# An encoder block with two attention branches: who turns mixer B's values to token-major order

**Profiler page.** How to read it: one execution, slowest core, us unless ns; L and a number is a source line. 1 busy time by engine, 2 the same in 40 slices (tenths; PEclk the granted TensorE clock), 3 DMA queues, 4 the chain that set the end, 5 groups by cost and what they waited for, 6 DMA issues and landing times.

```text
span 1163.9 us, 17990 instructions; the slowest of 8 cores (1159.9 to 1163.9 us)
## 1 busy us (share of the span) xinstructions
PE 1125.6 (97%) x5996; PEld 558.1 (48%) x5996; DVE 640.3 (55%) x1028; ACT 517.4 (44%) x914; POOL 81.3 (7%) x166
## 2 busy tenths in 40 slices
PE   3899999999999999999999999999999999999996
PEld 2668544444444545554554454444444444444443
DVE  4779878888886665664755655521222212122155
ACT  4664788888886544544543543411111111112232
POOL 1000100000000000000000000011111101010000
PEclk9899999999999999999999999999999999999998
DMA  7982721122232324333333320255666645449533
GB/s 199 237 266 37 122 42 29 27 37 37 37 73 37 55 37 71 57 55 55 56 55 53 61 48 1 57 97 92 113 100 109 103 72 83 72 93 244 130 145 144
DMA packets 28761, 100.15 MB, mean 86 GB/s; under 512 B 3168, under 2 KB 7280, under 8 KB 25600
## 3 DMA queue, kind: packets, MB, share of 16 engines
q0 software_dynamic: 20400, 63.34, 33.0%
q1 hardware_dynamic: 8272, 35.67, 9.0%
HBM read 153.87 MB, written 8.39 MB: 139 GB/s over the span
## 4 chain that ended last, share of the span: by engine, by line
PE 91%; DMA 5%; DVE 1%; issue 1%; ACT 1%; ACTq 0%; DVEq 0%; POOLq 0%; SPq 0%
PE pb L244 91%; DMA s_wsl<-w_in 2%; DVE s_gain L244 1%; DMA s_ybT<-xt 1%; DMA s_hT<-xt 1%; DMA s_yaT<-xt 1%; DMA s_arena<-xt 1%; ACT s_arena L244 0%; DVE s_arena L244 0%; ACT s_gain L244 0%; DVE s_yaT L244 0%; ACT s_wsl L244 0%; ACT s_stat L244 0%; ACTq L1524 0%; ACT s_rs L244 0%
## 5 line engine op out<-in xcount | busy, mean ns | idle before, releaser
L244 PE MATMUL pb<-s_hT,s_wsl 128*128 128x512 bf16 (+2 forms) x3584 | 747.6, 362 | 3.2 <-DVE s_hT L244 1.9
L244 PEld LDWEIGHTS pb<-s_hT,s_wsl 128*128 128x128 bf16 x3584 | 340.4, 98 | 360.3 <-issue 6.8
L244 ACT ACTIVATE s_arena<-pb 128x512 bf16<-128x512 f32 (+3 forms) x480 | 266.7, 574 | 251.6 <-PE pb L244 193.0
L244 DVE TENSOR_TENSOR s_arena<-pb,s_arena 128x512 f32<-128x512 f32 x96 | 72.3, 753 | 262.0 <-PE pb L244 256.8
L244 ACT ACTIVATE s_arena<-pb,s_mb 128x512 f32<-128x512 f32 x64 | 43.8, 687 | 245.3 <-PE pb L244 245.3
L244 PE MATMUL pb<-s_arena 128*128 128x512 bf16 (+3 forms) x704 | 136.3, 306 | 0.1
L244 DVE TENSOR_TENSOR s_arena<-s_arena 64x512 bf16<-64x512 f32 (+2 forms) x128 | 100.7, 787 | 18.5 <-ACT s_arena L244 11.9
L244 POOL DMA_DIRECT2D s_wsl<-w_in x92 | 49.1, 534 | 824.9 <-PE pb L244 745.1
L244 DVE TENSOR_TENSOR s_arena<-s_arena,s_rope 128x512 f32<-128x512 f32 (+3 forms) x136 | 89.9, 661 | 3.9
L244 PEld LDWEIGHTS pb<-s_arena 128*128 128x128 bf16 x704 | 59.1, 98 | 52.7 <-issue 0.4
L244 DVE TENSOR_TENSOR s_gain<-s_gain 128x512 f32<-128x512 f32 (+1 forms) x104 | 71.8, 691 | 19.0 <-ACT s_gain L244 8.7
(11 more groups left out here) (78 smaller groups left out, 668.6 us busy)
## 6 DMA issues: line engine op xcount, KB each, us to landing
s_wsl<-w_in POOLq DMA_DIRECT2D x92, 512.0 KB, 5.2
y<-s_arena SPq DMA_DIRECT2D x14, 512.0 KB, 2.7
s_yaT<-xt SPq DMA_DIRECT2D x6, 1024.0 KB, 9.7
s_arena<-xt SPq DMA_DIRECT2D x4, 1024.0 KB, 17.0
s_wsl<-wba POOLq DMA_DIRECT2D x16, 256.0 KB, 4.0
s_hT<-xr SPq DMA_DIRECT2D x4, 1024.0 KB, 16.2
s_hT<-wout POOLq DMA_DIRECT2D x8, 512.0 KB, 33.9
s_ybT<-xt SPq DMA_DIRECT2D x2, 1024.0 KB, 15.1
```

Source lines behind the costliest of these rows:

```text
L244: ins = getattr(engine, fn[0])(**fn[1])
```

**Old kernel.**

- time, median of 3 runs: 1165.56 us (1165.39 to 1167.42)
- profiled execution, its own time: 1165.73 us
- its span, slowest core: 1163.9 us (cores 1159.9 to 1163.9)
- TensorE busy: 1125.6 us (97%)
- VectorE busy: 640.3 us (55%)
- ScalarE busy: 517.4 us (44%)
- chain that ended last: PE 91%, DMA 5%

**Computes.**

```python
h = rms_norm(x, norm_gain[l])
proj = jnp.einsum('bsd,dc->bsc', h, w_in[l])
qa, ka, va, ga, qb, kb, vb, gb, za, zb = jnp.split(proj, split_at, axis=-1)
...
vb = vb.reshape(B, S, B_GROUPS, B_HEADS_PER_GROUP, HEAD_DIM)
for g, (window, dilation) in enumerate(B_PATTERNS):   # ((128, 1), (512, 4), (2048, 16))
    o_g, lse_g = dilated_band_attention(qb[:, :, g], kb[:, :, g], vb[:, :, g],
                                        dilation, window // (2 * dilation))
...
# in dilated_band_attention: scores, softmax over the band, then the sum over the keys
o = jnp.einsum('brnhqk,brnkhe->brnqhe', p.astype(v.dtype), vband)
...
merged = sigmoid(za + bias0) * pa + sigmoid(zb + bias1) * pb
x = rms_norm(x + jnp.einsum('bsd,de->bse', merged, w_out[l]), final_norm_gain)
```

**Patch.**

`trans` no longer issues transposes on TensorE, nor the VectorE copies that took them from PSUM to SBUF, and it takes no PSUM bank. Once the target buffer is free it issues one transposing DMA from `vTst` to `vtoks` on the SyncE queue, for all blocks of the step at once, and sets its flag as soon as that is issued in the order of the program. `Sched.dma` gets a parameter for it; its model of a transfer's time stays. Reader and writer keep their semaphores: `vtoks` is read, and `vTst` written again, only when the transfer has landed.

```diff
-    def dma(self, eng, out, in_, semname, reads=(), writes=()):
+    def dma(self, eng, out, in_, semname, reads=(), writes=(), turn=False):
...
-        fn = ("dma_start", dict(out=out, in_=in_))
+        fn = ("dma_start_transpose" if turn else "dma_start", dict(out=out, in_=in_))
...
             yield from ge(("vp", n), 1 + len(slices_of(GKTOK[g])))
-            for c0 in range(0, nch, 8):
-                cn = min(8, nch - c0)
-                b = yield from X.alloc("pj")
-                bank = pb[b][:].bitcast(BF16)
-                for c in range(cn):
-                    TR(bank[:, c * 128:(c + 1) * 128], vTst[:, (c0 + c) * 128:(c0 + c + 1) * 128], ["vTst"], [PS(b)],
-                       inc=(c == cn - 1))
-                yield
-                yield from X.until(partial(v_free, n))
-                CP(vtoks[n % 2][:, c0 * 128:(c0 + cn) * 128], bank[:, 0:cn * 128], [PS(b)], [("vtok", n % 2)])
-                X.free("pj", b)
-                yield
+            yield from X.until(partial(v_free, n))
+            S.dma("sp", vtoks[n % 2][:, 0:128 * nch].rearrange("p (c d) -> p c d", d=128), vTst[:, 0:128 * nch], "turn",
+                  reads=["vTst"], writes=[("vtok", n % 2)], turn=True)
             X.setf("trans", n + 1)
             yield
```

More of the change, by code:

```diff
@@ L125, in dma @@
         if self.cap is not None:
-            self.cap.append((eng, reads, writes, partial(self.dma, eng, out, in_, semname, reads, writes)))
+            self.cap.append((eng, reads, writes, partial(self.dma, eng, out, in_, semname, reads, writes, turn)))
             return None
-        fn = ("dma_start", dict(out=out, in_=in_))
+        fn = ("dma_start_transpose" if turn else "dma_start", dict(out=out, in_=in_))
         if semname not in self.dmasem:
```

**Effect.** New time over old: 0.9938, so faster.

| | before | after |
|---|---|---|
| time, median of 5 runs | 1166.33 us | 1159.87 us |
| ratio to before | | 0.9938 (0.9925 to 0.995) |
| profiled execution, its own time | 1165.73 us | 1160.58 us |
| its span, slowest core | 1163.9 us | 1159.0 us |
| all cores | 1159.9 to 1163.9 us | 1153.3 to 1159.0 us |

One of the five executions on each side fell into a slower state that the kernel before and the kernel after both show (1391.46 and 1244.5 us), and every ratio in this document leaves such executions out. The ratio is 7.2 us of 1166, with an interval from 5.8 to 8.7 us.

The account below looks back on a forecast made before the run. The prediction took TensorE to bound mixer B: 1165.6 - 8.4 us for the transposes = 1157.2, with a little added for the changed order: 1158 us. The range was 1154 to 1190 us.

Parts of the forecast that it names:

- TensorE bounds mixer B, so what leaves it shortens the end by its own length: Mixer B, 420 to 740 us: TensorE busy 320.00 of 320 us, so removed work shortens the end equally unless something new stops it.
- 148 transposes at 0.057 us are 8.4 us: Mixer B on TensorE: 9, 12 and 16 transposes for each of four heads go, about 0.057 us each, saving 8.4 us.
- The 0.8 us that the forecast added for the changed order: Whole kernel: a little added to 1157.2 us for the changed order, giving 1158 us.
- The copies and the PSUM banks are off the path: Mixer B: the VectorE copies and PSUM banks that go are off the path, as VectorE has slack (busy 196.64 of 320 us).
- A transfer stays hidden if it lands within about 14 us: Mixer B's 12 added transfers: values turned by 593.01, products reading them from 607.48, so some 14 us before TensorE waits.
- it should land within twice the time of a plain one: Mixer B's transposing transfers: dearer than plain ones (512 KB in 2.7 to 5.2 us), but hidden if landing within twice that.
- The way to the other side: Mixer B: transfers land in about 20 us, TensorE stands some 6 us in 12 steps; about 1229 us; slower given 0.30.

**Why the prediction was right.**

The main cause is the 148 transposes that TensorE no longer makes, in a stretch that TensorE bounds. That stretch is mixer B, from the load of its rotary table to the load of the final gain. It went from 410.3 to 402.4 us, and the engine's busy time in it fell by 8.10 us on the core that was read (core 7). With the transposes alone put back beside the transfers, their results unread and without the VectorE copies, the stretch was 410.7 us and the time that of the kernel before (ratio 1.000).

**TensorE bounds mixer B, so what leaves it shortens the end by its own length.** This held. On core 7 the engine stands for 1.43 us of 410.40 before and 1.53 of 402.40 after, at a granted clock of 1.00 both times.

**148 transposes at 0.057 us are 8.4 us.** The stretch gave 7.9 us, or 0.053 us each, and the kernel 7.2 us (5.8 to 8.7). The price was read as the step from one start to the next in a timeline, and it was slightly high for these transposes: the fall in busy time is 8.10 / 148 = 0.055 us. Put back in longer groups they cost 8.3 us, 0.056 us each. For back-to-back matmuls of 128 columns, the Trainium skill, in "TensorE: Matmul & The Clock Gate", section "Wait — 56ns, not 53.3ns?", gives a gap of 56 ns where the columns alone would take 53.3. The 0.67 us from the start of twelve transposes to the next matmul agrees with it. What lies between 7.9 and 7.2 us is within the interval; the start of the stretch, which differs by up to 6.6 us between cores, can account for it, but no run isolates that. The 0.8 us that the forecast added for the changed order has no row or run behind it.

**The copies and the PSUM banks are off the path.** Right. In the run that put only the transposes back the copies stayed away, and nothing of the gain remained.

**A transfer stays hidden if it lands within about 14 us, and it should land within twice the time of a plain one.** Both held, but the second was a guess, as no row had shown a transposing transfer. On the two cores that were read (1 and 7) the twelve landed 4.3 to 9.3 us after issue, below twice the 5.2 of the plain weight loads. The 14 us were read in one step with dilation 4 and taken for all. On core 7 the first product that reads the values came 12.2 us after issue at the least, in a step with dilation 1, and 21.6 at the most, and every transfer landed at least about 7 us before it. With the turn left out altogether, no transfers and no transposes, the stretch was 402.5 us, so the transfers cost nothing. The Trainium skill, in "Advanced Engine Details and Errata", section "X-Bar Transpose (TRN2)", says that transposing transfers are as fast as regular ones. Here they were somewhat slower: 288 to 512 KB landed in a median of 6.2 us, where the plain weight loads of 512 KB took 5.1 and plain stores of 512 KB 3.2, which mattered to no one.

**The way to the other side: transfers that land in 20 us, TensorE standing for 6 us in each of 12 steps, 72 us.** It didn't occur, but the mechanism is real, at a lower price. With each transfer done three times in a row the values of a step were there 13 to 20 us after the first issue (core 7). In its single execution that kernel took 1193.68 us: TensorE stood 27.7 us longer on that core, in eight of the twelve steps, and the stretch was 30 us longer over the cores. With each transfer done twice five of the eight cores lost nothing, but one lost 8.9 us, 5.0 in waits and 3.8 at a lower clock. The time, which is that of the slowest core, was back at that of the kernel before (1167.28 us beside about 1167.5). The gain thus rests on a margin of about one further transfer.

**What to carry to other kernels.**

Work that leaves an engine which is busy for over 99% of a stretch, as TensorE was here, is worth its length there, so price it by the step from one start to the next, not by the duration of one instruction (219 ns for a transpose that costs 55). Moving it to the DMA queues cost nothing here, because each landing fitted between the moment at which the source was complete and the first reader in the engine's fixed order: read that gap for each kind of step, and compare it with landings beside the other traffic, not alone. Where the profile names an engine for a wait, look for a transfer that landed just before the wait ended: two of the eight waits for tripled transfers were put down to VectorE. Measure between two marks around the touched stretch on every core: here these agreed within 0.2 us before and after, where the spans of the cores differ by 4 to 6.

**What the hardware showed beyond that.**

In the changed kernel a transposing transfer held the SyncE queue for 1.2 to 5.9 us (cores 1 and 7), where a plain 512 KB store took 0.33, and it landed later beside other traffic. In the DMA view of core 7 for two transfers of 16 blocks of 128 by 128 values each (columns: queue, packets, MB, share of 16 engines), first the last step, at 713.68, with no weight load beside it, then one at 528.43 beside the weight loads of the software queue:

```profile
q1 hardware_dynamic: 2080, 0.52, 63.8%
s_arena<-s_arena SPq DMA_TRANSPOSE x1, 4.3
```

```profile
q0 software_dynamic: 144, 0.52, 46.9%
q1 hardware_dynamic: 2080, 0.52, 39.1%
...
s_arena<-s_arena SPq DMA_TRANSPOSE x1, 8.0
```

The same 0.52 MB in 2080 packets of about 256 bytes took 4.3 us alone and 8.0 us beside as many bytes of weights; the two other transfers of this size on that core, also beside weight loads, took 7.8 and 9.2 us.

Waits of a few microseconds cost more than their length. With each transfer done three times the stretch of core 7 reads (columns: the stretch, its length, then busy us and instructions of TensorE, its weight loads, VectorE, ScalarE and GpSimd, then granted clock, DMA share, GB/s):

```profile
332.51:774.16 441.65, 412.40 (x2266) 201.87 (x2264) 246.16 (x392) 199.10 (x362) 23.25 (x52) 0.97 0.48 79
```

TensorE stood for 29.25 us, 27.7 more than in the changed kernel, but the same 2266 instructions also took 412.40 us instead of 400.87. The granted clock accounts for it: 412.40 us at a mean of 0.97 are 400 us at 1.00, the full 2.4 GHz. Of the windows of 20 us, those without a wait of over 1 us have 1.00, but for one right behind a wait of 2.23 us (0.92). Four with a wait of 2.8 to 3.8 us have 0.91, two with a wait of 2.6 us stayed at 1.00, and the one with the wait of 7.02 us has 0.83 (columns as above, of the engines TensorE alone):

```profile
690.00:710.00 20.00, 12.98 (x71) 0.83 0.40 64
710.00:730.00 20.00, 20.00 (x112) 1.00 0.58 87
```

So after most of the waits TensorE ran for a while at the lower of its two levels, 1.2 GHz. Of the 39 us that this core lost, 11.5 are slower matmuls.
